# First attention interleaved with its projections and output product, and three steps from scores to turning in both attentions

### What is the reference?

```python
for layer in range(2):
    if layer == 0:
        q, kc, vc, ks, vs, kw, vw, g, qm = split_cols(x @ a_w_in, A_IN_SIZES)   # 12 heads of 64, one key/value head
        k_cmp, v_cmp = nsa_compress(kc, pe_k, w1_k, w2_k), nsa_compress(vc, pe_v, w1_v, w2_v)   # 15 blocks of 32 rows, stride 16
        gates = sigmoid(g)                              # one for each head and branch: compressed, selected, window
        o_main = nsa_attention(q, k_cmp, v_cmp, ks, vs, kw, vw, gates, rel_bias)
    else:
        k, v = split(x @ shared_w_kv)
        q, qm = split_cols(x @ b_w_in, B_IN_SIZES)
        o_main = causal softmax(q k / 8 + rel_bias[bucket]) v           # 12 heads of 64; 256 rows are one block
    o_mem = softmax(qm km / 8) vm, with km, vm = split(mem @ w_mem_kv)  # 4 heads of 64 over 256 memory rows
    mix = concatenate([o_main, o_mem]) @ w_out
    x = layer_norm(ALPHA * x + mix)
    x = layer_norm(ALPHA * x + conv_ffn(x))
return x
```

### Which lines change?

The first attention becomes a function that is called step by step, as the second one was, and a list (`first_attention`) fixes where its steps lie among the projections, the compression and the output product. The memory units go first. The first layer's scores, turning and outputs use the second layer's banks (4 and 5, 6, 7) so that banks 0 to 3 stay with the projections. In both attentions the turning comes three steps after the scores (`LATE = 3`), there are eight logit buffers instead of six and four turned buffers instead of two, and in a set of two units the scores stand between the two turnings. VectorE makes the inputs of the compression and the compressed softmax at their places in the list. The output product of layer 0 is accumulated pair by pair in the four banks: pairs 6, 7, 0, 1, 2, 3 between steps, pairs 4 and 5 after the last. The scratch arrays of the compression move to another area, and the loads of the two halves of the output weight change places. The diff, cut to its core:

```diff
-LOGITS = 6
-LAG = 4
-LATE = 2
+LOGITS = 8
+LATE = 3
...
+def first_attention():
+
+
+    return [("a_q", 0), ("a_kv", 0), ("a_q", 1), ("a_q", 2), ("a_kv", 1), ("cmp_h", 0), ("a_qm", 0), ("cmp_hT", 0), ("step", 0),
+            ("a_v", 0), ("cmp_kv", 0), ("step", 1), ("mem_a", 2), ("cmp_l", 0), ("mem_a", 3), ("step", 2), ("mem_b", 0), ("step", 3),
+            ("step", 4), ("mem_b", 1), ("step", 5), ("cmp_pT", 0), ("step", 6), ("summed", 6), ("step", 7), ("step", 8), ("summed", 7),
+            ("step", 9), ("step", 10), ("summed", 0), ("step", 11), ("step", 12), ("summed", 1), ("step", 13), ("step", 14), ("step", 15),
+            ("summed", 2), ("step", 16), ("step", 17), ("summed", 3), ("step", 18), ("step", 19), ("last", 0)]
...
-            ("b_k", 2), ("step", 11), ("b_q", 2), ("step", 12), ("begun", 0), ("step", 13), ("begun", 1), ("step", 14), ("begun", 2),
-            ("step", 15), ("begun", 3), ("step", 16), ("step", 17), ("step", 18)]
+            ("b_k", 2), ("step", 11), ("b_q", 2), ("step", 12), ("step", 13), ("begun", 0), ("step", 14), ("begun", 1), ("step", 15),
+            ("begun", 2), ("step", 16), ("begun", 3), ("step", 17), ("step", 18), ("step", 19)]
...
-        units += main + memory if layer == 0 else memory + main
+        units += memory + main
...
-        pT = [take(4 * P) for _ in range(2)]
+        at_tail = ARENA - UNIT // 2
+        pT = [take(4 * P) for _ in range(2)] + [view(at_tail + i * 4 * P, 4 * P) for i in range(2)]
...
-            layer, kind, _, _, _ = att[u]
-            return 4 + seg if layer else u % 4 if kind == "nsa" else 2 * (u % 2) + seg
-
-        def turned_bank(u):
-            return 6 if att[u][0] else 4 + u % 2
-
-        def output_bank(u):
-            return 7 if att[u][0] else 6 + group_of(u)[0] % 2
+            _, kind, _, _, h = att[u]
+            return 4 + (h % 2 if kind == "nsa" else seg)
+
+        turned_bank, output_bank = 6, 7
+
+        def sets_of(layer):
+
+            mine = [u for u, key in enumerate(att) if key[0] == layer]
+            return [[u, u + 1] if att[u][1] == "nsa" else [u] for u in mine if att[u][1] != "nsa" or att[u][4] % 2 == 0]
...
-                    if att[together[0]][1] == "nsa":
-                        before = together[-1] - 4
-                        if before >= mine[0]:
-                            pe.wait_ge(at_m, halves_by(before))
+                    _, kind, pair, _, _ = att[together[0]]
+                    if kind == "mem":
+                        wait_emptied(pe, "b_qm" if layer else "a_qm")
+                    else:
+                        wait_emptied(pe, "b_q" if layer else "a_q", pair // 2)
+                        wait_emptied(pe, *(("b_k", pair // 2) if layer else ("a_kv", 1)))
+                    before = together[0] - 1
+                    if before >= sets[0][0]:
+                        pe.wait_ge(at_m, halves_by(before))
+                    if kind == "nsa":
...
-                if layer == 1:
-
-                    def step(i):
-                        if i < len(mine):
-                            scores([mine[i]])
-                        if LATE <= i < len(mine) + LATE:
-                            trans(mine[i - LATE])
-                        if i >= LATE + 1:
-                            values([mine[i - LATE - 1]])
-                    return step
-                sets = [mine[i:i + 2] for i in range(0, len(mine), 2)]
-                lag = LAG // 2
-                for i in range(len(sets) + lag + 1):
+                def step(i):
+                    older = sets[i - LATE] if LATE <= i < len(sets) + LATE else []
+                    if len(older) == 2:
+                        trans(older[0])
                     if i < len(sets):
                         scores(sets[i])
-                    if lag <= i < len(sets) + lag:
-                        for u in sets[i - lag]:
-                            trans(u)
-                    if i >= lag + 1:
-                        values(sets[i - lag - 1])
+                    if older:
+                        trans(older[-1])
+                    if i >= LATE + 1:
+                        values(sets[i - LATE - 1])
+                return step
...
+            def mixed_ready(layer, k):
+                pe.wait_ge(at_oc, 8 * layer + (k - PAIRS + 1 if k >= PAIRS else MEM_PAIRS + k + 1))
+
+            def a_out_part(job, ks):
+                tb, n = job // 2, job % 2
+                w = wait_weights(pe, ("a_out", n)).rearrange("p (k n) -> p k n", n=HALF)
+                b = to_fill(pe, "a_out", job) if ks[0] == PAIRS else bank[jobs.bank("a_out", job)]
+                for k in ks:
+                    mixed_ready(0, k)
+                    last = pe.matmul(b[:, :], headT[:, k, tb * P:(tb + 1) * P], w[:, k, :], start=k == PAIRS, stop=k == PAIRS - 1)
+                return last
+
+            step = attend(0)
+            for what, i in first_attention():
+                if what == "step":
+                    step(i)
+                elif what == "summed":
+                    for job in range(4):
+                        a_out_part(job, (i,))
+                elif what == "last":
+                    for job in range(4):
+                        a_out_part(job, (4, 5)).then_inc(job_done, 1)
+                elif what[:3] == "cmp":
+                    compressed(what)
+                elif what[:3] == "mem":
+                    mem_product(what, i)
+                else:
+                    first_projections(what, i)
...
                 def trans(u):
                     act.wait_ge(at_t, u + 1)
-                    if u >= 2:
-                        act.wait_ge(at_o, u - 1)
+                    if u >= 4:
+                        act.wait_ge(at_o, u - 3)
                     n = 2 * width(u)
-                    act.activation(pT[u % 2][:, 0:n], bank[turned_bank(u)][:, 0:n], ACT.Copy).then_inc(at_tc, 1)
-
-                def step(i, lag, size=1):
...
+                def set_step(i):
+                    if layer and i >= LATE + 2:
+                        outputs(sets[i - (LATE + 2)][-1])
                     for u in sets[i] if i < len(sets) else []:
                         biased(u)
-                    for u in sets[i - late] if i >= late else []:
-                        outputs(u)
                     for u in sets[i - 1] if 1 <= i < len(sets) + 1 else []:
                         row_scale(u)
+                    if not layer and i >= LATE + 1:
+                        outputs(sets[i - (LATE + 1)][-1])
+                return set_step, len(sets)
...
-            attend(0)
+            attention_step, _ = attend(0)
+            for what, i in first_attention():
+                if what == "step":
+                    attention_step(i)
+                elif (what, i) == ("a_kv", 0):
+                    block_inputs()
+                elif what == "cmp_l":
+                    block_shares()
```

More of the change, by code:

```diff
@@ L238, in plan_jobs @@
     add_normed("xTa")
[L239 to L251, removed]
+    for what, i in first_attention():
+        if what in ("cmp_hT", "cmp_l", "cmp_pT"):
+            for part in range(2):
+                j.add_part(what, part, "V" if what == "cmp_l" else "A")
+        elif what not in ("step", "summed", "last"):
+            j.add_part(what, i, "A")
     j.add("a_out", "V", 4)
@@ L649, in _ @@
                 last_job["w_in", c] = job
-            for c, job in ((0, ("a_q", 1)), (1, ("a_kv", 1)), (2, ("a_qm", 0))):
+            for c, job in ((0, ("a_q", 1)), (1, ("a_kv", 1)), (2, ("a_v", 0))):
                 last_job["a_in", c] = job
@@ L821, in _ @@
             second = first_unit["second"]
-            for u in (0, 1, 2, 3, 4, 5, 8, 9, 7, 10):
+            for u in (0, 1, 2, 3, 4, 5, 8, 9, 10, 7):
                 load(second + u)
@@ L1363, in attend @@
             def attend(layer):
-                mine = [u for u, key in enumerate(att) if key[0] == layer]
+                sets = sets_of(layer)
                 def score_parts(u):
@@ L1458, in values @@
                         g, first = group_of(u)
-                        if first and layer == 1:
+                        if first:
                             pe.wait_ge(at_oc, g)
-                        elif first and g >= 2:
-                            pe.wait_ge(at_oc, g - 1)
                     if kind == "nsa":
@@ L1517, in tiles @@
                 last.then_inc(job_done, 1)
[L1519 to L1573, removed]
-                    for tb in range(TB):
-                        last = pe.transpose(b[:, i * T + tb * P:i * T + (tb + 1) * P],
-                                            pc[:, tb, (2 * j + i) * P:(2 * j + i + 1) * P], ident[:, :])
-                last.then_inc(job_done, 1)
@@ L1578, in _, with first_projections @@
-            for name, i in (("cmp_l", 0), ("cmp_l", 1), ("a_qm", 0), ("mem_b", 1), ("cmp_pT", 0), ("cmp_pT", 1)):
-                wait_emptied(pe, name, i)
-            attend(0)
-            pe.wait_ge(at_oc, 8)
```

(108 more changed lines are left out.)

173 lines of the change are left out of this document (68 added, 105 removed).

### What does the profiler show before the change?

The page is one execution under the profiler, slowest core; times in us unless marked ns, Lnnn a source line. Parts: engine busy times, 40 slices in busy tenths (PEclk is TensorE's granted clock), DMA queues, the critical chain, the costliest instruction groups (busy, mean ns, idle before and its releaser), DMA issues.

```text
span 1456.9 us, 18488 instructions
## 1 busy us (share of the span) xinstructions
PE 1243.3 (85%) x7508; PEld 804.0 (55%) x7520; DVE 475.5 (33%) x1174; ACT 264.2 (18%) x683; POOL 320.4 (22%) x336
## 2 busy tenths in 40 slices
PE   7999988766557656667998789999999999999997
PEld 6764544322212212222776548999447664999843
DVE  3342614101100100011105814444574213544457
ACT  4313521000000000000214612111002322111100
POOL 5000100000000000000001333978300103687800
PEclk9999999988878787889998999999999999999999
DMA  9632234999999999999826008654244019554400
GB/s 330 213 136 112 116 150 165 423 429 427 429 428 428 429 428 430 428 425 406 277 78 212 1 19 269 204 175 174 93 167 144 1 66 295 185 178 174 145 1 29
DMA packets 102357, 335.71 MB, mean 230 GB/s; under 512 B 6712, under 2 KB 58224, under 8 KB 88333
## 3 DMA queue, kind: packets, MB, share of 16 engines
q1 hardware_dynamic: 99670, 326.33, 58.2%
q0 software_dynamic: 2416, 8.30, 1.7%
q10 hardware_dynamic: 199, 0.06, 0.0%
HBM read 333.59 MB, written 2.86 MB: 231 GB/s over the span
## 4 chain that ended last, share of the span: by engine, by line
PE 68%; DMA 17%; DVE 7%; issue 2%; POOL 2%; ACT 2%; SPq 1%; DVEq 0%; ACTq 0%; POOLq 0%
PE bank L844 21%; PE bank L1590 17%; DMA ring<-in_w_expert_up 16%; PE bank L1640 8%; PE bank L1187 6%; PE bank L1205 3%; PE bank L1744 2%; PE bank L1447 1%; PE bank L1214 1%; PE bank L1009 1%; PE bank L1510 1%; PE bank L1420 1%; SPq L723 1%; PE bank L839 1%; PE bank L1404 1%
## 5 line engine op out<-in xcount | busy, mean ns | idle before, releaser
L844 PE MATMUL bank<-wide_rows,ring 128*128 128x256 f32 (+3 forms) x672 | 152.3, 381 | 2.2 <-DVE arena L2245 1.7
L844 PEld LDWEIGHTS bank<-wide_rows,ring 128*128 128x128 f32 (+1 forms) x672 | 126.5, 195 | 26.5 <-issue 6.2
L1187 PE MATMUL bank<-ring,arena 128*32 128x512 f32 x512 | 73.5, 727 | 61.2 <-DMA ring<-in_w_expert_up 60.2
L1590 PE MATMUL bank<-R,arena 128*128 128x128 f32 x1056 | 125.1, 275 | 0.0
L1590 PEld LDWEIGHTS bank<-R,arena 128*128 128x128 f32 x1056 | 121.5, 192 | 0.0
L1187 PE MATMUL bank<-wide_rows,arena 128*32 128x512 f32 x128 | 71.3, 708 | 55.1 <-DMA arena<-in_w_expert_up 55.1
L2510 DVE TENSOR_TENSOR arena<-arena,bank 64x512 f32<-64x512 f32 x16 | 11.1, 691 | 297.4 <-ACT arena L1947 297.4
L2975 POOL DMA_DIRECT2D wide_rows<-in_g_final x1 | 0.6, 572 | 477.0 <-PE bank L1205 477.0
L844 PE MATMUL bank<-ring,wide_rows 128*128 128x512 f32 (+2 forms) x256 | 101.3, 551 | 0.2 <-issue 0.2
L1590 PE MATMUL bank<-wide_rows,ring 128*128 128x128 f32 x704 | 92.9, 279 | 4.9 <-ACT wide_rows L1932 4.2
L1590 PEld LDWEIGHTS bank<-wide_rows,ring 128*128 128x128 f32 x704 | 86.4, 195 | 5.7 <-ACT wide_rows L1932 4.6
(11 more groups left out here) (368 smaller groups left out, 1907.9 us busy)
## 6 DMA issues: line engine op xcount, KB each, us to landing
ring<-in_w_expert_down SPq DMA_DIRECT2D x30, 2048.0 KB, 14.2
ring<-in_ffn_w_in SPq DMA_DIRECT2D x44, 1024.0 KB, 7.8
ring<-in_w_expert_gate SPq DMA_DIRECT2D x16, 2048.0 KB, 22.8
ring<-in_w_expert_up SPq DMA_DIRECT2D x16, 2048.0 KB, 31.6
arena<-in_w_expert_up SPq DMA_DIRECT2D x14, 2048.0 KB, 31.2
ring<-in_ffn_w_out SPq DMA_DIRECT2D x10, 2048.0 KB, 8.0
ring<-in_w_in SPq DMA_DIRECT2D x7, 2048.0 KB, 15.9
arena<-in_w_expert_gate SPq DMA_DIRECT2D x7, 2048.0 KB, 25.9
```

Source lines behind the costliest of these rows:

```text
L844: last = pe.matmul(dst, lhsT, rhs, start=k == 0, stop=k == len(pairs) - 1)
L1187: last = pe.matmul(bank[e % 2][at:at + SLOTS, :], xg_tile(e % 2, k)[:, SLOTS * r:SLOTS * r + SLOTS], w[r][:, kk, :], start=k == 0, stop=k ...
L1590: last = pe.matmul(up_banks[layer][u % 4][i][:, at * P:(at + 1) * P], weights(k), columns(k), start=k == 0, stop=k == KT // 2 - 1)
```

### What were the times without the change?

| | us |
|---|---|
| time, median of 3 runs (1453.5 to 1458.21) | 1458.04 |
| the profiled execution, its own time | 1458.86 |
| its span in the trace | 1456.9 |
| TensorE busy (share of the span) | 1243.3 (85%) |
| VectorE busy | 475.5 (33%) |
| GpSimd busy | 320.4 (22%) |
| ScalarE busy | 264.2 (18%) |
| first attention in the trace, from the last transposes before it to its last output copy | 784.7 to 850.0 |
| output product behind it | from 850.0, 20.4 long |

### What was predicted before the run?

The prediction took TensorE, with its idle time and slow clock around the first attention, as the bound: 25.1 us at stake, about 8 returning. 1458 - 17 (first attention) - 1 (second) gives about 1440 us, between 1434 and 1449.

### Did it help?

Change in run time: -1.1%.

The changed kernel takes 1442.36 us (median of 4 runs, 1437.43 to 1443.68), the kernel before 1457.81 us (median of 4, 1453.5 to 1458.21). The ratio is 0.9891, 95% interval 0.9875 to 0.9907. The profiled execution took 1441.76 us, its span is 1440.0 us against 1456.9 us.

A forecast was written before the change was run, and what follows sets the result against it.

The forecast's parts named there:

- idle time and slow clock are the prize: First attention and the stretch behind it: 17.8 us idle, about 4.8 and 2.5 us slow clock, 25.1 us together.
- the interleaving fills the start of the attention: First attention: some 26 us of projections and compression products were to go between its steps.
- In steps without other work TensorE still waits, some 4 us in all: First attention: with score, turning and output banks single, TensorE still waits an estimated 4 us of the time at stake.
- The first attention gains 17 us: First attention: 25.1 us at stake, less about 8 us that returns, leaves a gain of 17 us.
- VectorE's compressed softmax holds back the next scores by 2 to 3 us: First attention: the compressed softmax, in one piece on VectorE, delays the next scores by 2 to 3 us.
- The last output copy and what is left of the slow clock cost 2 us: First attention: the last output copy and remaining slow clock take back 2 us more of the gain.
- The output product: Layer 0: 24 of 32 matmuls (15.3 of 20.4 us) move between steps into gaps, leaving 5.1 us behind the last copy.
- The second attention gives back 1 us, perhaps 2: Second attention: idle for only 3.7 us of 105; three steps there return 1 us, perhaps 2.
- The slower outcome that was named: Both attentions: single banks make each of sixteen sets 2 us longer, second attention loses too, about 1466 us; slower had chance 0.04.

### Why was the prediction right, and where its sizes were off?

The prediction was 1440 us, between 1434 and 1449, with 17 us from the first attention and 1 to 2 us from the second. Measured were 1442.4 us against 1457.8, a ratio of 0.989 (0.9875 to 0.9907). The first attention gave 4 us less than forecast and the second 1.5 us more than the sum used, so part of the closeness is luck: two errors that offset each other.

The main cause, as the runs have it: the work from the first projection to the end of the first attention's output product became 13.1 us shorter (171.6 to 158.4 us), 7.2 us by less idle time of TensorE and 6.0 us by shorter matmuls and transposes at a granted clock of 0.99 instead of 0.94; the second attention became 2.5 us shorter. The stage's gain needs two things together: that projections, compression and output product stand between the attention's steps (with the banks and the order of units that go with it), and that the turning comes three steps after the scores instead of two. With the third step and its eight buffers alone that stage gained 5.6 us, with the interleaving alone 3.0 us, and together they gave 13.1. Of the interleaved work, the projections at the first steps brought 5.0 us and the output product between the later ones 3.6 us, each measured by taking it out of the changed kernel. The second attention's 2.5 us come with the third step alone: 125.99 us with it, its buffers and its list and nothing else, 128.48 us without it.

Point by point:

- That TensorE bounds this stage, that no work of its own is saved, and that idle time and slow clock are the prize (25 us were put at stake) held. The trace after has the same matmuls in fewer microseconds (146.39 instead of 152.35 us busy).
- That the interleaving fills the start of the attention held. With all projections put back ahead of the attention, and all else as changed, the stage took 5.0 us more.
- "In steps without other work TensorE still waits, some 4 us in all" was the term that was mis-sized. The stage kept 12.0 us of idle time, 6.4 of them in four waits of 1.61 us at the second turning of a wide set. The prediction reckoned from VectorE's and TensorE's work for a set (2.9 and 2.7 us) and gave the single banks no price of their own. What made these four waits was the order of ScalarE's program over a single turning bank: the copy that frees the bank stood behind four exponentials. With only that copy moved between the exponentials the waits fell from 1.61 to 0.29 us and the stage from 158.4 to 153.0 us. A kernel with the third step but without interleaving, which kept two turning banks and four score banks, took 6.91 us for two later sets, the changed one 7.42 us without its part of the output product. The Trainium skill, TensorE: Matmul & The Clock Gate, section "Architectural detail: the array is 16× 32×32, not 1× 128×128", says that ScalarE and VectorE take their instructions strictly in order; the trace agrees, as the copy began at 812.95 although its data were ready at 811.26.
- "The first attention gains 17 us" followed from that term and came out at 13.1; some 12 us of the 25 at stake stayed, where 8 had been reckoned.
- "VectorE's compressed softmax holds back the next scores by 2 to 3 us" did not happen: VectorE was done with it at 776.15, TensorE worked on products of the memory rows meanwhile, and the longest wait of scores there was 0.34 us.
- "The last output copy and what is left of the slow clock cost 2 us" was near: before its last part the output product did not wait, and one of its parts took 5.40 us instead of 3.70, which is 1.7 us.
- The output product was read too small: the 20.4 us ended where the window of the timeline did, and it ran on to 877.6, 27.7 us long. So 24 of its 32 matmuls are about 20.8 us and not 15.3, and the other 8 took 7.1 us behind the last copy, not 5.1. The sum did not suffer, as this work moves and does not vanish. That it fills gaps was only partly true: with all of it behind the attention the stage took just 3.6 us more, and two sets took 7.49 us without a part of it between them against 7.42 us beside one.
- "The second attention gives back 1 us, perhaps 2" was small: 2.5 us. Before it waited 2.9 us there for GpSimd's product, afterwards not at all.
- The slower outcome that was named, in which single banks cost each of the sixteen sets 2 us, did not come. Its 1466 us do not follow from its own terms either: sixteen times 2 us on 1440 us are 1472 us. The single turning bank did make TensorE wait, but for 1.61 us in four sets and for under 0.8 us elsewhere. With two steps instead of three the interleaved kernel had four waits of 2.48 us instead, for GpSimd's product itself, and 153.3 us of TensorE busy time instead of 146.4. Only turning and output have a single bank; the scores have two, one for each unit of a set.

### What carries over to other kernels?

When a stage is interleaved, look for the waits that lie inside a step (a bank freed by an in-order engine whose copy stands behind longer work): work put between steps does not touch them. A name in a wait's row is worth a look at the shapes: if the product named has the operands of another unit, find what else the instruction needs, here a bank. And lag and interleaving should be tried together: here a third step from scores to turning alone gave 5.6 us, interleaving alone 3.0 us, and both 13.1.

### What did the runs show of the hardware?

Where TensorE waited less, its clock was higher. For the work from the first projection to the end of the first output product TensorE was busy for 152.35 us at a granted clock of 0.94 in the kernel before, with 19.2 us of idle time between; for 146.39 us at 0.99 in the changed one, with 12.0 us; and for 144.94 us at 1.00 with 8.1 us where the copy stood between the exponentials. One place in the changed kernel, the second of two equal parts of the output product, behind waits of 0.72 and 1.61 us:

```profile
791.42 3.70 PE L1583 MATMUL bank<-ring,R 128*128 128x512 f32 x8
...
798.69 0.71 PE L1401 MATMUL bank<-arena 64*128 64x128 f32 x8 [0.72 <-DVE arena L2692]
801.01 0.63 PE L1420 MATMUL bank<-ident,arena 128*128 128x128 f32 x4 [1.61 <-POOL arena L3021]
801.57 0.88 PE L1447 MATMUL bank<-arena 128*64 128x128 f32 x12
802.38 5.40 PE L1583 MATMUL bank<-ring,R 128*128 128x512 f32 x8
```

The same eight instructions take 5.40 instead of 3.70 us, at a mean granted clock of 0.68, so part of them ran at the lower of the clock's two levels (1.2 and 2.4 GHz). The wait of 1.61 us recurs at 813.67, 824.62 and 835.58, there without one of 0.72 us ahead of it, and the next part of the output product takes 3.70 us each time. In the kernel with all projections first the pair of waits (0.73 and 1.61 us) was again followed by a slow part, 5.05 us, and the 1.61 us alone three times by one of 3.70.

But one and the same wait is not always followed by a fall. In the first feed-forward's output product, which no edit touches, TensorE waits 1.98 or 1.99 us in the traces of all seven kernels. The four instructions that start about 1 us behind the wait took 1.88 us in five of them, and 3.36 and 3.14 us in the kernel before and in the kernel with all projections first:

```profile
1041.75 3.36 PE L1640 MATMUL bank<-arena 128*128 128x512 f32 x4
```

The Trainium skill, TensorE: Matmul & The Clock Gate, section "HAM oscillation — how this bites in real kernels", describes a kernel whose clock falls in the waits for transfers between its groups of matmuls. In the places above the falls came behind waits of TensorE too, here for other engines and none longer than 1.99 us.

A tiny VectorE instruction can be held by GpSimd. VectorE's product of row factors (128x2, L2714) took 0.16 us by itself and 1.02 us when GpSimd's product of 128x512 began 0.03 us ahead of it; its end at 816.19 falls within 0.04 us of the end of the first of GpSimd's two products (half of 2.17 us behind 815.14). Beside products of 128x256 (1.32 us for two, from 812.26) it took 0.60 us, from 812.29:

```profile
814.90 0.16 DVE L2714 TENSOR_TENSOR small<-small 128x2 f32<-128x2 f32 x1
...
815.14 2.17 POOL L3021 TENSOR_TENSOR arena<-arena,small 128x512 f32<-128x512 f32 x2 [1.56 <-DVE small L2714]
815.17 1.02 DVE L2714 TENSOR_TENSOR small<-small 128x2 f32<-128x2 f32 x1
```

By the Trainium skill, SBUF — State Buffer, section "SBUF: two separate sides", a VectorE instruction with two inputs in SBUF and a GpSimd instruction that reads SBUF share one pair of ports, as an exclusive lock that the first to start holds for its whole instruction. These rows agree with that (0.16 against 0.60 and 1.02 us). In the kernel before, fourteen such products took 6.7 us between 800 and 827 (0.48 us each), so part of the 2.9 us of VectorE's work for a set, from which the prediction reckoned, is time in which it was held.
